# Down weights of the experts loaded four consecutive rows to a partition

### What does this kernel compute?

```python
def block_ffn(args):
    xb, e = args
    hdn = jax.nn.silu(xb @ w_gate[e]) * (xb @ w_up[e])
    return hdn @ w_down[e]
```

### What was edited?

The rows of a down matrix are spread differently over the partitions: partition p gets rows 4p to 4p+3 in place of rows p, p+128, p+256 and p+384. The chunks of the gated rows follow: chunk f is columns f, f+4, f+8, ... in place of columns 128f to 128f+127. The same edit is made in the loop for experts with more than 64 tokens, which these inputs don't enter.

```diff
-            sp.dma_start(WD[k], t["w_exp_down"][layer, e].rearrange("(c p) n -> p c n", p=128)).then_inc(ld_wd[k], 16)
+            sp.dma_start(WD[k], t["w_exp_down"][layer, e].rearrange("(p c) n -> p c n", c=FC)).then_inc(ld_wd[k], 16)
...
             def transpose_h(h, out):
+                h = h.rearrange("n (p c) -> n p c", c=FC)
                 for f in range(FC):
-                    last = tr(out[:, CAP * f:CAP * f + CAP], h[:, 128 * f:128 * f + 128], None)
+                    last = tr(out[:, CAP * f:CAP * f + CAP], h[:, :, f], None)
                 return last
```

More of the change, by code:

```diff
@@ L439, in experts @@
                         sp.dma_start(WU[0], t["w_exp_up"][layer, e].rearrange("(p c) f -> p c f", c=DC)).then_inc(s["w"], 16)
-                        sp.dma_start(WD[0], t["w_exp_down"][layer, e].rearrange("(c p) n -> p c n", p=128)).then_inc(s["w"], 16)
+                        sp.dma_start(WD[0], t["w_exp_down"][layer, e].rearrange("(p c) n -> p c n", c=FC)).then_inc(s["w"], 16)
                 sp.wait_ge(s["dn"], n_more)
```

### Where does the old version spend its time?

How to read it: one execution, slowest core, us unless ns; L and a number is a source line. 1 busy time by engine, 2 the same in 40 slices (tenths; PEclk the granted TensorE clock), 3 DMA queues, 4 the chain that set the end, 5 groups by cost and what they waited for, 6 DMA issues and landing times.

```text
span 1491.9 us, 14846 instructions
## 1 busy us (share of the span) xinstructions
PE 1287.9 (86%) x5760; PEld 584.5 (39%) x5760; DVE 328.2 (22%) x1086; ACT 259.9 (17%) x569; POOL 120.1 (8%) x167
## 2 busy tenths in 40 slices
PE   7999999689988998898884998769988989889892
PEld 5756544433323332333223775433333323323230
DVE  0153225522111111111004222431111111111004
ACT  1123340121111111111113000111111111111113
POOL 3101110100000100000001000100100010000001
PEclk9999799779999999999996999769999999999996
DMA  8840534939999999999998344349999999999983
GB/s 212 220 170 21 170 99 173 415 139 421 417 421 420 420 422 420 421 420 417 422 361 303 147 169 171 137 158 373 422 421 420 421 419 421 420 420 421 420 351 100
DMA packets 94940, 474.29 MB, mean 318 GB/s; under 512 B 16147, under 2 KB 21827, under 8 KB 78484
## 3 DMA queue, kind: packets, MB, share of 16 engines
q1 hardware_dynamic: 82700, 456.65, 76.1%
q0 software_dynamic: 11104, 13.80, 3.6%
q10 hardware_dynamic: 1064, 2.86, 0.7%
HBM read 474.85 MB, written 22.52 MB: 333 GB/s over the span
## 4 chain that ended last, share of the span: by engine, by line
PE 41%; DMA 37%; SPq 7%; issue 7%; DVE 5%; POOL 2%; ACT 1%; ACTq 0%; POOLq 0%; DVEq 0%
DMA mem<-w_exp_up 34%; PE bank L1577 9%; PE bank L1574 7%; SPq L406 7%; PE bank L1696 6%; PE bank L1589 4%; PE bank L1458 4%; PE bank L1270 4%; ACT mem L648 1%; PE bank L1421 1%; PE bank L1528 1%; DVE mem L1220 1%; DMA mem<-y_rows 1%; PE bank L1340 1%; PE bank L1358 1%
## 5 line engine op out<-in xcount | busy, mean ns | idle before, releaser
L1577 PE MATMUL bank<-mem 128*64 128x512 f32 x1024 | 497.5, 643 | 86.5 <-DMA mem<-w_exp_up 86.5
L1574 PE MATMUL bank<-mem 128*64 128x512 f32 x1024 | 507.4, 645 | 4.2 <-ACT mem L648 3.0
L1577 PEld LDWEIGHTS bank<-mem 128*64 128x64 f32 x1024 | 145.4, 147 | 349.6 <-issue 221.6
L648 ACT COPY mem<-bank 64x512 f32<-64x512 f32 (+7 forms) x351 | 169.8, 503 | 568.8 <-PE bank L1589 194.5
L1589 PE MATMUL bank<-mem 128*64 128x512 f32 x1024 | 241.9, 605 | 2.1 <-DVE mem L1192 2.1
L1187 DVE TENSOR_TENSOR mem<-mem,bank 64x512 f32<-64x512 f32 x64 | 44.3, 692 | 612.8 <-ACT mem L651 612.8
L1574 PEld LDWEIGHTS bank<-mem 128*64 128x64 f32 x1024 | 141.5, 147 | 78.4 <-issue 70.6
L1270 PE MATMUL bank<-mem 128*128 128x128 f32 (+4 forms) x790 | 123.8, 290 | 54.8 <-DVE mem L1059 15.3
L1270 PEld LDWEIGHTS bank<-mem 128*128 128x128 f32 (+4 forms) x790 | 89.2, 166 | 151.7 <-issue 104.4
L651 ACT ACTIVATE mem<-bank 64x512 f32<-64x512 f32 x64 | 37.6, 588 | 590.4 <-PE bank L1577 590.4
L1589 PEld LDWEIGHTS bank<-mem 128*64 128x64 f32 x1024 | 70.7, 138 | 122.0 <-issue 115.6
(11 more groups left out here) (184 smaller groups left out, 622.3 us busy)
## 6 DMA issues: line engine op xcount, KB each, us to landing
mem<-w_exp_gate SPq DMA_DIRECT2D x64, 2048.0 KB, 33.0
mem<-w_exp_up SPq DMA_DIRECT2D x64, 2048.0 KB, 31.4
mem<-w_exp_down SPq DMA_DIRECT2D x64, 2048.0 KB, 35.2
mem<-w_conv_in SPq DMA_DIRECT2D x6, 2048.0 KB, 19.8
mem<-w_attn_in SPq DMA_DIRECT2D x5, 2048.0 KB, 16.6
mem<-w_attn_out SPq DMA_DIRECT2D x1, 4096.0 KB, 16.4
mem<-cache_k_a SPq DMA_DIRECT2D x16, 256.0 KB, 2.5
mem<-y_rows SPq DMA_DIRECT2D x8, 512.0 KB, 6.3
```

The source lines that it names most:

```text
L648: return nc.scalar.copy(out, in_)
L1574: mm(out[0:CAP, :], x[:, c, :], wg[:, c, :], start=c == 0, stop=c == DC - 1)
L1577: last = mm(out[CAP:2 * CAP, :], x[:, c, :], wu[:, c, :], start=c == 0, stop=c == DC - 1)
```

### What were the times without the change?

| what | value |
|---|---|
| median time of 3 runs | 1493.34 us (1493.04 to 1494.23) |
| span of the profiled execution | 1491.9 us |
| TensorE matmuls busy | 1287.9 us (86%) |
| weight loads into TensorE busy | 584.5 us (39%) |
| VectorE, ScalarE, GpSimd busy | 328.2, 259.9, 120.1 us |
| chain that ended last: TensorE, DMA | 41%, 37% (up weights 34%) |
| TensorE idle until up weights landed (L1577) | 86.5 us, 46 times |
| time from issue to landing: gate, up, down weights | 33.0, 31.4, 35.2 us |
| moved by DMA | 474.29 MB in 94940 packets |

### What was expected?

The prediction took weight transfers, not TensorE, to bound the two expert stages. Fewer packets were to save 58 x 0.20 = 12 us, with transposes costing the same, giving 1482 us, range 1475 to 1491.

### Faster or slower?

Faster: a run takes 0.89% less time than it did.

The changed kernel takes 1480.91 us (median of 4 runs, 1478.63 to 1485.03), the kernel before 1493.78 us in the same comparison: 12.9 us less, ratio 0.9911 with a 95% interval from 0.9892 to 0.993.

What follows compares the result with a forecast made beforehand.

Steps and rivals of the forecast that it cites:

- the expert stages are bound by the transfer of weights: Two expert stages: 16 DMA engines busy throughout at 419 GB/s; TensorE waits for up weights 46 times, 86.5 us.
- the 58 of 64 experts: Expert weight loads: some six of 64 load while DMA engines are not the limit; 58 x 0.20 = 12 us goes.
- packets have a fixed cost of an estimated 8.5 ns: Down loads: 8.5 ns a packet beyond its bytes; 384 packets fewer over 16 engines save 0.20 us an expert.
- it is the packets alone: Down loads: the same bytes in 128 packets of 16 KB, not 512 of 4 KB, account for the 12 us.
- transposing every fourth column costs the same: Gated rows' four transposes, 0.46 us: expected unchanged, as gathered rows are already read at a stride of eight.
- this would not reach the end in any case: Expert steps on TensorE: a little over 1 us of slack in most, from waits for up weights.
- The strongest way to a slower kernel: Doubled 0.46 us transposes, no packet gain: 18 of 64 steps lengthen by 8 us, to 1501 us; slower had chance 0.05.

### Why was the prediction right?

The kernel was predicted to take 1482 us and took 1480.91. The main cause of the 12.9 us is that the full DMA engines move the weights at a higher rate, 426 in place of 420 GB/s, mainly because the down weights come in larger packets. With the new load alone, and the transposes as before, the kernel took 1480.77 us (ratio 0.9913, 0.99 to 0.9926), and with the new transposes alone 1494.74 us (0.9999, 0.9988 to 1.0011).

**That the expert stages are bound by the transfer of weights: right.** From 340 to 600 us the DMA rate rose from 420 to 426 GB/s at full share. One expert's 6.29 MB then take 14.77 us in place of 14.98, 0.21 us less (0.20 was forecast), and the 58 of 64 experts that the prediction took to be loaded at full DMA engines 12.2 us less. While that was gained TensorE was busy 12.2 us longer, and its wait for up weights fell from 86.5 to 63.7 us.

**That packets have a fixed cost of an estimated 8.5 ns: right in size, and about two thirds of the cause.** The estimate came from the rates of the convolution weights (2 KB packets) and of the expert mix (8 KB on average). With the new rows kept but packets of 4 KB forced by gaps in SBUF, the kernel took 1491.88 us (ratio 0.9971): most of the gain gone, though each partition still read 16 KB in one piece. Split once more, into 2 KB, the kernel before slowed by 17.8 us to 1512.77 (ratio 1.0132). Per packet, by the rates from 340 to 600 us and per one of 16 engines:

| compared | GB/s | packets per expert | ns per packet |
|---|---|---|---|
| before and after | 420, 426 | 384 fewer | 0.21 us x 16 / 384 = 8.8 |
| with gaps and after | 422, 426 | 384 fewer | 0.14 us x 16 / 384 = 5.8 |
| 2 KB and before | 411, 420 | 512 more | 0.33 us x 16 / 512 = 10 |

The rates are rounded to 1 GB/s; the bytes moved in these 260 us (109.26 MB before, 110.87 after, 109.79 with gaps, 106.97 at 2 KB) give 9.1, 6.0 and 10.0 ns. The single packets' records, 87.7 ns at 2 KB to 618.1 ns at 16 KB, put it at an estimated 11 ns or so, a little more than the rates do. That the forecast of 1482 us came within about 1 us is in part luck: it put the whole 12 us down to the number of packets, and some two thirds belong to that. The Trainium skill, on the page "DMA: Bandwidth & Descriptors", section "Why small descriptors are slow (HBM only)", gives a fixed overhead of about 3 cycles per packet. If these are cycles of the 850 MHz in its section "Where 436 GB/s comes from", that is an estimate of 3.5 ns. The direction agrees; the runs here show 6 to 10 ns, and the measurement decides.

**That it is the packets alone: not so.** About a third of the gain (a seventh to a half, by the interval) stayed with 4 KB packets as long as a partition's four rows were read in one piece (422 GB/s), and none of it when two loads each took every second row, so that the packets of a load were 8 KB apart in memory (1495.09 us, ratio 1.0004, 420 GB/s). A 4 KB packet took 160.9 ns in the first, 162.7 in the second and 162.9 in the kernel before. Reading the rows in one piece is the likely reason, not a shown one. The number of loads isn't the reason, as the kernel before has one load and 82700 packets like the kernel with gaps; but the gaps also change the addresses in SBUF, and this was not separated.

**That transposing every fourth column costs the same: wrong.** A transpose went from 236 to 293 ns and its weight load from 139 to 209, so the four of a step take 0.69 us in place of 0.46, 14.8 us in all. The step that failed was to infer it from the token rows, which are transposed by every eighth column: that they are strided already says what they cost, not what they would cost unstrided. The row it was read from held a warning: three transposes of token rows in 0.50 us are 0.17 us each, though of 128 rows, against 0.12 for one of the 64 gated rows; strided, one of these takes 0.17 us too. The Trainium skill, on the page "SBUF — State Buffer", section "Door 1: The DMA port swizzle (why `[64,N]` ≈ `[32,N]`)", has SBUF serve lines of 16 bytes, with a penalty for each access that goes to a new line. Every fourth float32 is on a new line, and the slower weight load agrees with it. The same note calls strides free up to 4 float32 values; at a step of exactly 4 the weight load was half as long again here, and the measurement decides.

**That this would not reach the end in any case: right, and shown.** The strongest way to a slower kernel was that doubled transposes would lengthen the 18 of 64 steps that don't wait for up weights. The transposes did grow, by half, and the time did not follow: with them alone it stayed at 1494.74 us, and in the profiled execution TensorE's wait for up weights gave up 11.1 of the 14.8 us. So a delay in a step without a wait must have been taken up by a later step's wait; the DMA engines set the pace.

### What carries over to other kernels?

Where DMA engines are full and TensorE waits for weights, lay the rows of a matrix out so that each partition receives one contiguous piece, and permute the contraction order of the other operand to match. Going from packets of 4 KB to 16 KB, this gave 6 GB/s on 420 here, while 2 KB cost 9. Price what the permutation does to the other operand separately: here it cost TensorE 14.8 us, which was free because TensorE had waits to spare (86.5 us before, 63.7 us in 31 waits still left after). In a kernel bound by TensorE the same edit can be expected to lose; no run here shows that.

### What was not expected of the hardware?

- A strided read of the 64 gated rows at a step of 16 bytes made the weight load half as long again (139 to 209 ns).
- At full DMA engines a packet's time on the weights' queue grew nearly in a straight line from 2 to 16 KB (87.7, 162.9, 313.7, 618.1 ns), with a fixed part that is still seen at 8 KB: the kernel with 8 KB packets, in two loads for each matrix, ran at 424 GB/s, that with 16 KB at 426.
- Of two layouts with 82700 packets each on the weights' queue, the one that reads 16 KB in one piece per partition ran at 422 GB/s and the one with rows 128 apart at 420, ratio 0.9971 (0.9956 to 0.9987). The first also leaves gaps in SBUF, and its rate is that of one of its fastest executions. Its 4 KB packets took 160.9 ns each in place of 162.9.
- The up weights' time from issue to landing grew, from 31.4 to 36.2 us, in the faster kernel: it includes the wait behind other loads in the queue, and is no measure of the rate.
